# Rotary embedding of queries and keys split between VectorE and GpSimd in a two-layer hybrid attention block

### What does this kernel compute?

```python
def rotary(t, pos):
    half = HEAD_DIM // 2
    inv_freq = ROPE_THETA ** (-jnp.arange(half, dtype=jnp.float32) / half)
    ang = pos.astype(jnp.float32)[:, None] * inv_freq[None, :]
    cos = jnp.cos(ang).astype(t.dtype)
    sin = jnp.sin(ang).astype(t.dtype)
    t1, t2 = t[..., :half], t[..., half:]
    return jnp.concatenate([t1 * cos - t2 * sin, t2 * cos + t1 * sin], axis=-1)

def hybrid_mixer(h, w_in, rel_bias, w_branch_a, w_branch_b, w_out, pos):
    proj = h @ w_in
    ...
    qa, ka = rotary(qa, pos), rotary(ka, pos)
    ...
    merged = gate_a * (ya @ w_branch_a) + gate_b * (yb @ w_branch_b)
    return merged @ w_out

def reference(...):
    for l in range(DEPTH):
        x = x + 0.5 * swiglu(rms_norm(x, ffn1_norm[l]), ffn1_w_up[l], ffn1_w_down[l])
        x = x + hybrid_mixer(rms_norm(x, mix_norm[l]), w_in[l], ...)
        x = x + 0.5 * swiglu(rms_norm(x, ffn2_norm[l]), ffn2_w_up[l], ffn2_w_down[l])
    return rms_norm(x, final_norm)
```

### What was edited?

GpSimd computes the second half of each rotated head (`t2*cos + t1*sin`), VectorE the first half (`t1*cos - t2*sin`). Before, VectorE did both. GpSimd gets its three calls of `rope` in its own stream behind `norm_factors`, and waits on the same two events as VectorE. TensorE's transposes and ScalarE's next write of `qk_raw` now wait for a count from each engine.

```diff
--- before.py
+++ after.py
@@ -212,8 +212,10 @@
-        rope_done = sem("rope_done")
-        rope_part = sem("rope_part")
+        rope_dve = sem("rope_dve")
+        rope_dve_part = sem("rope_dve_part")
+        rope_pool = sem("rope_pool")
+        rope_pool_part = sem("rope_pool_part")
@@ -420,6 +422,20 @@
+            def rope(l, i):
+
+                heads = qk_raw[:, :, :].rearrange("p t (h s d) -> p t h s d", h=8, s=2)
+                turned = qk_rot.rearrange("p t (h s d) -> p t h s d", h=8, s=2)
+                c = cos.unsqueeze(2).to_broadcast([P, TT, 8, HALF])
+                s = sin.unsqueeze(2).to_broadcast([P, TT, 8, HALF])
+                pool.wait_ge(proj_read, l * 16 + 2 * i + 2)
+                if i >= 1:
+                    pool.wait_ge(qkT_done, l * 5 + i)
+                pool.tensor_tensor(rope_tmp[:, 2], heads[:, :, :, 1, :], c, ALU.mult).then_inc(rope_pool_part, 1)
+                pool.tensor_tensor(rope_tmp[:, 3], heads[:, :, :, 0, :], s, ALU.mult).then_inc(rope_pool_part, 1)
+                pool.wait_ge(rope_pool_part, l * 6 + 2 * i + 2)
+                pool.tensor_tensor(turned[:, :, :, 1, :], rope_tmp[:, 2], rope_tmp[:, 3], ALU.add).then_inc(rope_pool, 1)
+
@@ -439,6 +455,8 @@
                 norm_factors(l * PHASES + 1)
+                for i in range(GROUPS):
+                    rope(l, i)
@@ -566,7 +584,8 @@
-                            act.wait_ge(rope_done, (l * GROUPS + min(i, GROUPS)) * 2)
+                            act.wait_ge(rope_dve, l * GROUPS + min(i, GROUPS))
+                            act.wait_ge(rope_pool, l * GROUPS + min(i, GROUPS))
@@ -785,12 +804,10 @@
                 if i >= 1:
                     dve.wait_ge(qkT_done, l * 5 + i)
-                for j, (half, turn) in enumerate(((0, c), (1, s), (1, c), (0, s))):
-                    dve.tensor_tensor(rope_tmp[:, j], heads[:, :, :, half, :], turn, ALU.mult).then_inc(rope_part, 1)
-                for half, op in ((0, ALU.subtract), (1, ALU.add)):
-                    dve.wait_ge(rope_part, l * 12 + 4 * i + 2 * half + 2)
-                    dve.tensor_tensor(turned[:, :, :, half, :], rope_tmp[:, 2 * half], rope_tmp[:, 2 * half + 1],
-                                      op).then_inc(rope_done, 1)
+                dve.tensor_tensor(rope_tmp[:, 0], heads[:, :, :, 0, :], c, ALU.mult).then_inc(rope_dve_part, 1)
+                dve.tensor_tensor(rope_tmp[:, 1], heads[:, :, :, 1, :], s, ALU.mult).then_inc(rope_dve_part, 1)
+                dve.wait_ge(rope_dve_part, l * 6 + 2 * i + 2)
+                dve.tensor_tensor(turned[:, :, :, 0, :], rope_tmp[:, 0], rope_tmp[:, 1], ALU.subtract).then_inc(rope_dve, 1)
@@ -1087,7 +1104,8 @@
-                    pe.wait_ge(rope_done, (l * GROUPS + i + 1) * 2)
+                    pe.wait_ge(rope_dve, l * GROUPS + i + 1)
+                    pe.wait_ge(rope_pool, l * GROUPS + i + 1)
```

### Where does the old version spend its time?

The page is one execution under the profiler, slowest core; times in us unless marked ns, Lnnn a source line. Parts: engine busy times, 40 slices in busy tenths (PEclk is TensorE's granted clock), DMA queues, the critical chain, the costliest instruction groups (busy, mean ns, idle before and its releaser), DMA issues.

```text
span 1194.6 us, 16435 instructions
## 1 busy us (share of the span) xinstructions
PE 1165.7 (98%) x5608; PEld 962.9 (81%) x5608; DVE 723.2 (61%) x939; ACT 550.6 (46%) x694; POOL 72.2 (6%) x73
## 2 busy tenths in 40 slices
PE   4999999999999999999999999999999999999996
PEld 3888888888888888888878888888888888888885
DVE  4655557755675765555575555587557567655554
ACT  3444445555544544443444444454555445444442
POOL 1500002100200010000010000110002001000000
PEclk9999999999999999999999999999999999999998
DMA  8965566553344465555646555755443435655551
GB/s 249 273 231 186 189 198 224 191 170 134 117 148 177 142 211 176 189 197 179 204 156 209 184 178 187 270 167 186 142 134 114 159 141 176 215 196 187 189 179 36
DMA packets 146163, 214.68 MB, mean 180 GB/s; under 512 B 7616, under 2 KB 112192, under 8 KB 145856
## 3 DMA queue, kind: packets, MB, share of 16 engines
q1 hardware_dynamic: 143584, 209.02, 52.3%
q0 software_dynamic: 1920, 3.20, 1.2%
q10 hardware_dynamic: 608, 1.80, 0.6%
HBM read 212.89 MB, written 4.19 MB: 182 GB/s over the span
## 4 chain that ended last, share of the span: by engine, by line
PE 71%; issue 25%; DVE 1%; POOL 1%; DMA 1%; ACT 1%; SPq 0%; DVEq 0%; POOLq 0%; ACTq 0%
PE bank L974 22%; PE bank L976 21%; PE bank L975 21%; PE bank L1135 2%; PE bank L1108 1%; PE bank L1038 1%; DMA raw<-ffn_w_up_dram 1%; PE bank L1120 1%; PE bank L1098 1%; PE bank L1009 1%; ACT w_hi L478 0%; POOL y L453 0%; DVE w_lo L675 0%; DVE qk_raw L880 0%; POOL o_dil L447 0%
## 5 line engine op out<-in xcount | busy, mean ns | idle before, releaser
L675 DVE TENSOR_TENSOR w_lo<-raw,w_hi 128x2048 fp32r<-128x2048 f32 x191 | 442.3, 2318 | 239.5 <-ACT w_hi L478 239.5
L478 ACT ACTIVATE w_hi<-raw 128x2048 fp32r<-128x2048 f32 x191 | 365.3, 1916 | 246.5 <-PE bank L976 235.9
L974 PE MATMUL bank<-w_hi,a_hi 128*128 128x512 f32 (+1 forms) x1152 | 461.3, 400 | 4.9 <-DVE w_lo L951 4.0
L976 PE MATMUL bank<-w_hi,a_lo 128*128 128x512 f32 (+1 forms) x1152 | 447.5, 388 | 0.0
L975 PE MATMUL bank<-w_lo,a_hi 128*128 128x512 f32 (+1 forms) x1152 | 446.4, 388 | 0.0
L974 PEld LDWEIGHTS bank<-w_hi,a_hi 128*128 128x128 f32 x1152 | 217.2, 189 | 50.9 <-issue 9.2
L976 PEld LDWEIGHTS bank<-w_hi,a_lo 128*128 128x128 f32 x1152 | 216.7, 188 | 45.9
L975 PEld LDWEIGHTS bank<-w_lo,a_hi 128*128 128x128 f32 x1152 | 217.4, 189 | 39.2
L974 PE MATMUL bank<-w_hi,hT_hi 128*128 128x512 f32 x352 | 137.9, 392 | 0.4 <-DVE hT_lo L766 0.4
L976 PE MATMUL bank<-w_hi,hT_lo 128*128 128x512 f32 x352 | 137.1, 389 | 0.0
L975 PE MATMUL bank<-w_lo,hT_hi 128*128 128x512 f32 x352 | 137.0, 389 | 0.0
(11 more groups left out here) (83 smaller groups left out, 671.6 us busy)
## 6 DMA issues: line engine op xcount, KB each, us to landing
raw<-ffn_w_up_dram SPq DMA_DIRECT2D x176, 512.0 KB, 4.6
raw<-w_in_dram SPq DMA_DIRECT2D x92, 512.0 KB, 4.4
raw<-ffn_w_down_dram SPq DMA_DIRECT2D x88, 512.0 KB, 3.9
raw<-w_out_dram SPq DMA_DIRECT2D x16, 512.0 KB, 3.7
raw<-w_branch_b_dram SPq DMA_DIRECT2D x8, 512.0 KB, 4.0
bias_rows<-na_rel_bias_dram POOLq DMA_DIRECT2D x24, 128.0 KB, 4.9
gain<-gains_dram SPq DMA_DIRECT2D x6, 512.0 KB, 5.3
bias<-bias_rows SPq DMA_DIRECT2D x2, 1536.0 KB, 8.6
```

The lines of the kernel that those rows point to most:

```text
L478: act.activation(w_hi[slot][:, :], raw[slot][:, :], ACT.Copy).then_inc(hi_done, 1)
L675: dve.tensor_tensor(w_lo[slot][:, :], raw[slot][:, :], w_hi[slot][:, :].bitcast(F32), ALU.subtract).then_inc(lo_done, 1)
L974: pe.matmul(dst, s_hi, m_hi, start=start, stop=False)
L976: return pe.matmul(dst, s_lo, m_hi, start=False, stop=stop)
```

### What were the times without the change?

| | |
|---|---|
| median of three runs | 1196.43 us (1196.4 to 1197.71) |
| the profiled execution | 1196.43 us, its span 1194.6 us, granted clock 0.997 |
| TensorE matmuls busy | 1165.7 us (98%) |
| VectorE busy | 723.2 us (61%) |
| ScalarE busy | 550.6 us (46%) |
| GpSimd busy | 72.2 us (6%) |
| chain that ended last | PE 71%, issue 25%, DVE 1%, POOL 1%, DMA 1%, ACT 1% |

### Did it help?

Slower: a run takes 0.73% more time than it did.

The changed kernel takes 1205.22 us (median, 1204.69 to 1205.37) against 1196.41 us: 8.8 us more, ratio 1.0073 (1.006 to 1.0085). It is slower, as forecast, by 0.7%.

A forecast was written before the change was run, and what follows sets the result against it. TensorE was taken to bound the kernel where the change acts; six rotations, each 4.2 us late, sum to 25 us, to 1221 us (12 us, to 1208, without the subtraction in between). Predicted 1220 us, range 1206 to 1228.

The forecast's parts named there:

- TensorE has no slack at the transposes: At each of six rotations TensorE needs the block at 227.94, VectorE ends at 227.84: 0.1 us slack, later ends stop TensorE.
- the two engines exclude each other on these operations: In the rotation VectorE and GpSimd are served one operation at a time, as when a 2.29 us subtraction lasted 4.92 us.
- the next w_lo subtraction, 2.3 us, would get in front of one of GpSimd's operations: At each rotation, let in before GpSimd's last or second operation, it makes 4.3 to 4.5 us late in all; likelier case.
- the forecast order: In each rotation VectorE, ready first after each GpSimd operation, gets its next w_lo subtraction in before GpSimd's last or second operation.
- the 25 us of the forecast: Sum over the six rotations with the w_lo subtraction in between: 6 x 4.2 = 25 us, to 1221 us.
- six turns cost 5.8 us and end 2.0 us late: Each rotation: 3 x 0.62 + 3 x 1.30 = 5.8 us, ending about 229.9; alone 6 x 2.0 = 12, to 1208 us.
- VectorE's saved time returns nothing: VectorE's saved 12 us gain nothing, as TensorE doesn't wait for it elsewhere in this stretch.
- the other side: Rotation halves run side by side or GpSimd slips under the preceding subtraction, done by 227.9: 1196.4 us; same 0.07.

### Why the prediction had the direction right and the size wrong

The main cause of the slowdown: VectorE and GpSimd don't work side by side on a rotation, they alternate. Each rotation is served in six turns, three of 1.14 us on GpSimd and three of 0.55 us on VectorE, 5.09 us in place of 3.62 us on VectorE alone, and TensorE waits for the difference six times: 6 x 1.47 = 8.8 us, the measured loss. With the same division of work but one operand of each VectorE operation in PSUM, the engines overlapped and the kernel took 1197.69 us instead of 1205.22.

- **That TensorE has no slack at the transposes: right.** Before, VectorE ended 0.1 us ahead of them. The waits of TensorE's weight loads there rose from 1.2 to 10.1 us, those of its matmuls from none to 7.5 us, and the distance between transposes of consecutive groups from 11.80 to 13.27 us.
- **That the two engines exclude each other on these operations: right.** With VectorE's half left out, GpSimd's second and third operation took 1.29 us; beside it they were recorded with 1.74 and 1.60 us. So it wasn't the strides or the broadcast factor. The w_lo subtraction behind them (VectorE's `raw` minus `w_hi`, for the weights) showed the reverse, 2.77 instead of 2.29 us. With one operand of each VectorE operation in PSUM, GpSimd's took 1.29 us again. The Trainium skill, "SBUF — State Buffer", section "Who interferes with whom", says that a VectorE instruction with two SBUF inputs contends with a GpSimd instruction that reads SBUF, and that whoever issues first holds the shared pair for the whole instruction; the trace agrees, with ends that follow each other at 1.14 and 0.55 us.
- **That the next w_lo subtraction, 2.3 us, would get in front of one of GpSimd's operations: wrong.** This is the step that failed, and it made 24 us out of what would have been 12. The prediction reasoned that VectorE is ready first after each GpSimd operation. But GpSimd is just as ready first after each VectorE operation, so VectorE gets one operation at a time. It has three of its own to do ahead of the subtraction in program order, and GpSimd had started first: `qk_raw` was complete 1.2 us before VectorE was through with the earlier subtraction. So VectorE's third came last of all six, and the subtraction after it. When GpSimd was made to wait for VectorE's half, the forecast order did appear: the subtraction got between its first and second operation, the second took 3.31 us, and TensorE waited 25.1 us in all, the 25 us of the forecast. As waiting, the price was right, for an order that the changed kernel doesn't have. As time it was too low even for that order: this kernel took 35.3 us more in its one run, as TensorE's granted clock fell to 0.50 about the waits, and the prediction has no such term.
- **That six turns cost 5.8 us and end 2.0 us late: too dear, a second miss and a smaller one.** They cost 5.09 us. The prediction added up 1.30 us, the recorded time of one GpSimd operation, and 0.62, a quarter of the 2.49 us that four on VectorE took in a row. A turn is shorter, 1.14 and 0.55 us, so a part of an operation's own time passes while the other engine works. Six times 1.47 us is 8.8, not 12. With this term and without the subtraction the sum is 1205.2 us.
- **That VectorE's saved time returns nothing: consistent.** With VectorE's half left out altogether, 1.9 us less work a rotation, the kernel was still at 1197.6 us, not below 1196.1. There GpSimd's three operations in a row ended at TensorE's arrival or 0.1 us behind it, so the run doesn't show VectorE's part by itself.
- **That the other side would be no change, if the engines ran independently: nearly.** Overlapping for real gave 1197.69 us, 1.3 to 1.6 us above before, because GpSimd's chain of three alone needs 3.8 us from the end of the subtraction where VectorE's six needed 3.62.

Over two kernels the cost goes by the operations moved: one of the six on GpSimd gave +3.4 us, three gave +8.8 us, where a difference of 0.5 us for each moved operation makes 6 x 0.5 = 3.0 and 6 x 1.5 = 9.0.

### What carries over to other kernels?

Half of VectorE's work given to GpSimd is no halving while both read two SBUF operands: add the turns, and start with whoever is ready first, one operation each, in each engine's program order; a later operation overtakes only if its own engine has nothing left in front of it. Before moving work, look whether the consumer waits at that place and by how little: 0.1 us of slack at six places turned 1.5 us of lateness into the whole loss. If VectorE must run beside GpSimd, let it read one operand from PSUM.

### What did the runs show of the hardware?

- With both engines ready, the turn changed hands after every operation, in each of the six rotations (ends 1.14 and 0.55 us apart in turn), even where VectorE had the next one queued (its operations otherwise follow each other at 0.60 us).
- A wait of 1.26 us left TensorE's granted clock at 1.00 in the kernel after (its windows 225 to 255 us). Around each of six waits of 4.2 us the granted clock was 0.50 for a while: for some 5 us after the first, some 3.4 us at each of the others. These waits, 25.1 us as listed, cost 35.3 us in the one run; about 10 us, an estimate from that difference, were the clock. Between these two cases a stall's price was not linear in its length.
